# mLSTM heads of a three-block kernel: the scaling of the head values moves from VectorE to ScalarE

### What is the reference?

```python
def head_rmsnorm(h, w):
    nh, dh = h.shape[1], h.shape[3]
    y = h * lax.rsqrt(jnp.mean(h * h, axis=-1, keepdims=True) + EPS)
    return y * w.astype(jnp.float32).reshape(1, nh, 1, dh)

# in mlstm_chunkwise, for each chunk of 64 tokens
        h = num / jnp.maximum(jnp.abs(den), jnp.exp(-m_t))[..., None]

# in mlstm_mixer
    hh = mlstm_chunkwise(q, k, v, jnp.swapaxes(i_pre, 1, 2), jnp.swapaxes(f_pre, 1, 2))
    hh = merge_heads(head_rmsnorm(hh, norm_w)).astype(h.dtype) * jax.nn.sigmoid(o)
    return hh @ w_out
```

### What does the change do?

ScalarE gets a function, divided(h), that waits for the divisor of a head and writes the scaled values from PSUM to TS. It runs in slots 2 to 7, behind the exponentials and ahead of the high part of that slot, and again for heads 6 and 7 behind the slots. The squares of a head follow in the same slot as its scaling, one slot sooner than before. VectorE's m_divide stops at the reciprocal, and VectorE waits for head_out ahead of gate_heads and behind the last two heads.

```diff
+            def divided(h):
+
+                act.wait_ge(divisor_set, h + 1)
+                d = dcol[:, 8 + 2 * (h % 2):10 + 2 * (h % 2)]
+                for i in range(TT):
+                    ins = act.activation(TS[:, i, 128 * h:128 * h + 128], ps[:, m_bank_o(h), 256 * i:256 * i + 128],
+                                         ACT.Identity, scale=d[:, i:i + 1])
+                ins.then_inc(head_out, 1)
+
             def squares_of(h):
 
                 act.wait_ge(head_out, h + 1)
@@
                 if slot == M_HEADS - 1:
                     root(8)
+                if 2 <= slot < M_HEADS:
+                    divided(slot - 2)
                 take(M_SLOTS_ACT[slot])
-                if slot >= 3:
-                    squares_of(slot - 3)
+                if 2 <= slot < M_HEADS:
+                    squares_of(slot - 2)
             features_high(vec[:, V_MNORM:V_MNORM + 8], (0,))
-            squares_of(M_HEADS - 2)
-            squares_of(M_HEADS - 1)
+            for h in (M_HEADS - 2, M_HEADS - 1):
+                divided(h)
+                squares_of(h)
             root(8, 8)
@@
                 d = dcol[:, 8 + 2 * (h % 2):10 + 2 * (h % 2)]
-
+                at_least(dve, head_out, h - 1)
                 link(dve.scalar_tensor_tensor(d, ps[:, bank, 128:512:256], -1.0, ecol[:, :, h], ALU.mult, ALU.max))
                 link(dve.tensor_tensor(d, ps[:, bank, 128:512:256], d, ALU.max))
-                link(dve.reciprocal(d, d))
-                for i in range(TT):
-                    ins = dve.tensor_scalar(TS[:, i, 128 * h:128 * h + 128], ps[:, bank, 256 * i:256 * i + 128],
-                                            d[:, i:i + 1], None, ALU.mult)
-                both(ins, head_out, h + 1)
+                dve.reciprocal(d, d).then_inc(divisor_set, 1)
 
             def gate_heads(c):
 
                 dve.wait_ge(ogs_set, c + 1)
+                dve.wait_ge(head_out, 4 * c + 4)
@@
             m_divide(M_HEADS - 2)
             m_divide(M_HEADS - 1)
+            dve.wait_ge(head_out, M_HEADS)
             dve.sem_inc(heads_done, 1)
```

More of the change, by code:

```diff
@@ L337, in build @@
         dve_first, act_first = sem("dve_first"), sem("act_first")
-        head_out = sem("head_out")
+        head_out, divisor_set = sem("head_out"), sem("divisor_set")
         tile_low, kv_in = sem("tile_low"), sem("kv_in")
```

### Where does the old version spend its time?

One profiled execution on the slowest core, in us unless ns is written; L12 is line 12 of the kernel. 1 busy time (PEld: TensorE's weight loads), 2 busy tenths in 40 slices (PEclk: granted clock), 3 DMA queues, 4 the chain that ended last, 5 costly groups with the idle time before them and its releaser, 6 DMA issues.

```text
span 1418.2 us, 20572 instructions
## 1 busy us (share of the span) xinstructions
PE 1379.7 (97%) x8062; PEld 1169.2 (82%) x8062; DVE 1140.2 (80%) x1300; ACT 785.5 (55%) x856; POOL 6.3 (0%) x9
## 2 busy tenths in 40 slices
PE   5998999999999999999999999999999999999999
PEld 4987898998897878788788888787887787788887
DVE  3799997878898778989989898998887677676664
ACT  1655443335463747767777778666675433454442
POOL 0000000000000000000000000000000000000000
PEclk9999999999999999999999999999999999999999
DMA  9976698987554448999999999965454334456653
GB/s 354 352 285 222 225 354 323 328 289 254 174 173 143 174 175 271 343 355 310 342 341 324 335 351 342 331 233 181 149 178 149 119 119 159 140 177 215 196 160 111
DMA packets 200467, 345.89 MB, mean 244 GB/s; under 512 B 10592, under 2 KB 89024, under 8 KB 196288
## 3 DMA queue, kind: packets, MB, share of 16 engines
q1 hardware_dynamic: 193392, 338.71, 69.8%
q10 hardware_dynamic: 6992, 6.02, 1.4%
HBM read 343.66 MB, written 1.05 MB: 243 GB/s over the span
## 4 chain that ended last, share of the span: by engine, by line
PE 79%; DVE 12%; issue 4%; ACT 3%; DMA 1%; SPq 1%; DVEq 0%; ACTq 0%
PE ps L1504 20%; PE ps L1506 19%; PE ps L1505 19%; PE ps L1572 5%; DVE wlo L2506 4%; PE ps L1574 3%; ACT whi L695 2%; PE ps L2066 1%; DMA Z<-in_ada_w 1%; PE ps L1609 1%; PE ps L2309 1%; DVE Z L3000 1%; PE ps L2349 1%; DVE acc L2521 1%; PE ps L1550 1%
## 5 line engine op out<-in xcount | busy, mean ns | idle before, releaser
L2506 DVE TENSOR_TENSOR wlo<-raw,whi 128x2048 fp32r<-128x2048 f32 (+2 forms) x195 | 425.1, 2190 | 75.5 <-ACT whi L695 68.0
L695 ACT ACTIVATE whi<-raw 128x2048 fp32r<-128x2048 f32 (+2 forms) x195 | 357.6, 1836 | 222.4 <-PE ps L1506 186.0
L1504 PE MATMUL ps<-whi,AHL 128*128 128x512 f32 (+1 forms) x816 | 321.6, 394 | 6.2 <-DVE wlo L2506 3.3
L1505 PE MATMUL ps<-wlo,AHL 128*128 128x512 f32 (+1 forms) x816 | 312.1, 382 | 0.0
L1506 PE MATMUL ps<-whi,AHL 128*128 128x512 f32 (+1 forms) x816 | 311.9, 382 | 0.0
L1504 PEld LDWEIGHTS ps<-whi,AHL 128*128 128x128 f32 x816 | 153.8, 189 | 44.8 <-DVE wlo L2506 11.2
L1506 PEld LDWEIGHTS ps<-whi,AHL 128*128 128x128 f32 x816 | 153.6, 188 | 28.2
L1505 PEld LDWEIGHTS ps<-wlo,AHL 128*128 128x128 f32 x816 | 154.0, 189 | 24.6
L1504 PE MATMUL ps<-whi,HH 128*128 128x512 f32 x432 | 171.5, 397 | 1.1 <-DVE HL L3592 0.6
L1506 PE MATMUL ps<-whi,HL 128*128 128x512 f32 x432 | 168.4, 390 | 0.0
L1505 PE MATMUL ps<-wlo,HH 128*128 128x512 f32 x432 | 168.3, 390 | 0.0
(11 more groups left out here) (428 smaller groups left out, 1905.6 us busy)
## 6 DMA issues: line engine op xcount, KB each, us to landing
raw<-in_w_in SPq DMA_DIRECT2D x26, 1024.0 KB, 5.1
raw<-in_ada_w SPq DMA_DIRECT2D x25, 1024.0 KB, 6.8
raw<-in_moe_w_up SPq DMA_DIRECT2D x24, 1024.0 KB, 7.2
raw<-in_h_w_in SPq DMA_DIRECT2D x16, 1024.0 KB, 5.5
raw<-in_moe_w_gate SPq DMA_DIRECT2D x16, 1024.0 KB, 7.7
raw<-in_moe_w_down SPq DMA_DIRECT2D x16, 1024.0 KB, 6.4
acc<-in_moe_w_down SPq DMA_DIRECT2D x16, 1024.0 KB, 7.8
Z<-in_ada_w SPq DMA_DIRECT2D x14, 1024.0 KB, 6.9
```

Source lines behind the costliest of these rows:

```text
L695: act.activation(whi[:, h, 0:n], w.at[s][:, 0:n], ACT.Copy).then_inc(w_hi, 1)
L1504: pe.matmul(o, sh, mh, start=first, stop=False)
L1505: pe.matmul(o, sh, ml, start=False, stop=False)
L2506: dve.tensor_tensor(wlo[:, h, 0:n], w.at[s][:, 0:n], whi[:, h, 0:n].bitcast(fp), ALU.subtract)\
```

### What were the times without the change?

| what | value |
|---|---|
| time, median of 3 | 1420.89 us |
| the profiled execution: its own time, and its span | 1420.01 us, 1418.2 us |
| TensorE busy | 1379.7 us (97%) |
| VectorE busy | 1140.2 us (80%) |
| ScalarE busy | 785.5 us (55%) |
| mean granted TensorE clock | 0.996 |
| busy in 100 to 110 us: TensorE, VectorE, ScalarE | 10.00, 9.69, 6.37 us |
| busy in 110 to 120 us: TensorE, VectorE, ScalarE | 9.34, 9.55, 5.23 us |
| busy in 120 to 130 us: TensorE, VectorE, ScalarE | 8.72, 8.95, 7.77 us |

### What was predicted before the run?

It took handoffs among three engines, VectorE nearly full, and a 97% busy TensorE carrying delays to the end. Terms 2.8 - 0.7 + 0.3 = 2.4 us later gave 1423.3 us, with 8 chances in 10 for 1420.6 to 1426.0.

### Faster or slower?

New time over old: 1.0024, so close to no change.

| what | before | after |
|---|---|---|
| time, median of 14 runs each | 1420.38 us | 1424.29 us |
| ratio, 95% interval | | 1.0024 [1.0017, 1.0031], or 3.4 us |
| profiled execution: span | 1418.2 us | 1420.4 us |
| VectorE busy | 1140.2 us | 1135.5 us |
| ScalarE busy | 785.5 us | 790.5 us |

The means of the 14 runs lie 3.4 us apart, as the ratio says, and the medians 3.9 us; the text goes by the ratio. The work moved as written: in the profile VectorE lost 4.7 us and ScalarE gained 5.0 us. The kernel became slower by a quarter of a per cent.

The account below looks back on a forecast made before the run.

Parts of the forecast that it names:

- Step 1: Slot 2: ScalarE waits for head 0's divisor, the output gate starts near 105.4 us, TensorE's fifth half unit begins 2.8 us late.
- The pair of activations: ScalarE's two scaling activations per head, started back to back, in place of VectorE's two scalings: about 0.55 us.
- Step 2: Later TensorE waited 0.7 us for a low part; relieved VectorE has it ready sooner, so 0.7 us comes back.
- Step 3: Exponentials 5 and 6 about 2.0 us late; slot 6's scaling ahead of gate and head 7's exponential adds 0.3 us net.
- That this lateness comes from the wait for the banks: Late exponentials derived from TensorE's 2.8 us late start, awaiting banks the gate frees, less 0.7 us: about 2.0 us.
- Behind the slots ... nothing: Behind the slots VectorE waits for ScalarE's last scaling, which takes back what VectorE saved: no net change.
- Carried to the end by a busy TensorE: The 2.4 us sum reaches the program's end undiminished, because TensorE is 97% busy: 1423.3 us.

### Why was the prediction nearly right in size, and where its steps failed?

The forecast was 1423.3 us, a loss of 2.4 us; 1424.29 us was measured, a ratio of 1.0024 or 3.4 us. Main cause: the scaling and the squares were put into the slot in which the divisor is made. ScalarE takes its work in the order of the program, so it stood waiting for VectorE (3.03 us in slot 2), and the reading of the output gate's banks, the high parts and the exponentials behind the wait came late. Two kernels show it. With all scalings left on ScalarE but each moved one slot later, where the divisor is already made, and the squares back in their old places, the kernel took 1419.64 us against 1419.59 before, ratio 0.9999 [0.9990, 1.0007]. With the kernel before and only its squares one slot sooner, the ratio was 1.0017 [1.0008, 1.0027]. The place costs; the moved work costs nothing that the runs can tell from zero.

- Step 1, TensorE's fifth half unit of the gate 2.8 us late, because its banks are read late: right. It started at 106.62 us in place of 103.83, a wait of 2.53 us. The forecast of the gate's start, 105.4 us, is 0.2 us more than its own terms add up to (103.92 + 0.55 + 0.73); it came at 105.49. The pair of activations, put at 0.55 us, took 0.62 us.
- Step 2, 0.7 us given back, because a low part is ready sooner: right. The wait of 0.66 us before half unit 6 was gone, and this unit was late by 1.9 us.
- Step 3, the exponentials of heads 5 and 6 about 2.0 us late, and 0.3 us more in slot 6: the end point was right, the parts only roughly. The exponential of head 5 was 2.8 us late, that of head 6 1.85 us, and slot 6 added 0.6 us, so that of head 7 started 2.45 us late (125.23 against 122.78).
- That this lateness comes from the wait for the banks: half of it. With the gate read ahead of the first scaling that wait was gone, and the exponential of head 7 was still 1.25 us late, by ScalarE's own order: it waited 1.73 and 1.19 us for divisors. TensorE then waited 4.36 us for the scaling of head 5, its clock was at half, and the ratio stayed at 1.0023. The two delays overlap, and taking away the bank wait alone gained nothing that the ratio shows.
- "Behind the slots ... nothing": this is the step that failed. It left out that TensorE may write the values of head 7 only when head 5 has been scaled out of the same bank. The chosen order put this scaling behind the exponential of head 7 and a table load of 1.28 us. TensorE waited 2.75 us in place of 1.13, and after that its granted clock was 0.50, the 1.2 GHz level, in 130 to 132 us: two fp32 matmuls (four rows of the trace) took 3.53 us in place of 1.88. With six idle matmuls put into the wait they took 1.88 us again, and the out projection started 1.33 us sooner. That is the 1.3 us between the lateness of 2.45 us at the exponential of head 7 and of 3.75 us at the out projection.
- The same step was too low a second time, where it let VectorE's wait for the last scaling take back just what VectorE saved. VectorE waits 1.86 us for ScalarE's scaling of head 7 before its next low part, and the second group of transposes, in the out projection, is 0.42 us later still. The same 0.42 us shows in the kernel with the scalings one slot later, whereas the kernel with only the squares moved has 0.05 us.
- Carried to the end by a busy TensorE: nearly. Of 4.2 us, 0.55 us are absorbed where ScalarE waits for a weight transfer at about 383 us. The remaining 3.6 us agree with the 3.4 us of all runs.

The sum that the traces give is 2.45 + 1.3 + 0.4 - 0.55 = 3.6 us. That the time fell inside the range, 1.0 us above the forecast, was in part luck: two terms set at zero, 1.3 and 0.4 us, were small, and one that was left out worked the other way.

What stays open: scaling head 5 ahead of the root brought the out projection 0.84 us sooner in the trace, and the total did not show it (1.0030 [1.0018, 1.0041], six runs). One trace cannot say whether the clock fell elsewhere in those runs. Their granted clock was 0.9942 on average, no higher than the 0.9945 of the changed kernel over its 14 runs, against 0.9954 and 0.9957 over 18 and 31 runs of the kernel before. And how the 2.45 us would divide between the banks and ScalarE's order has no single answer, as the two overlap.

### What carries over to other kernels?

Before work goes to an idle engine, look up in the timeline when its input is made and what stands behind it in that engine's order; here ScalarE had room for the work, and waiting for its input ahead of other work cost 3.4 us. Follow every buffer that the moved work frees, up to the last head, where an unrelated table load may stand ahead of it. Two delays that overlap must be taken away together: with the wait for the banks removed alone, the ratio was 1.0023 in place of 1.0024.

### What did the runs show of the hardware?

- TensorE's granted clock fell behind some waits and not behind others of nearly the same length. Behind 2.75 us at 128 us it fell in the changed kernel. Near 530 us all eight profiled kernels wait at the same place. In the kernel before, the clock was 0.77 in 534 to 538 us, behind a wait of 2.55 us, and in the changed kernel 1.00 behind one of 2.70 us. Over the eight it fell behind waits of 2.14 to 2.73 us in five, and not behind 2.70 to 2.82 us in three: the length of the wait alone did not decide. One such fall moved the rest of the program by 1.3 us, so a difference of 1 or 2 us between two profiled spans may be only this. The Trainium skill, "TensorE: Matmul & The Clock Gate", Part 1, calls the warm-up at the start of a kernel run-variable. What varies here is a fall in the middle of the program.
- Part of the spread between executions goes with the clock: of 31 runs of the kernel before, the fastest, 1417.66 us, had a mean granted clock of 0.998, the slowest, 1422.80 us, 0.994.
- In the kernel with the gate read ahead of the first scaling, TensorE was idle from 122.5 to 126.87 us. The clock fell within that time, and it was 0.50 in each 2 us from 126 to 132 us. These are its windows (columns: busy us and count of TensorE, its weight loads, VectorE, ScalarE, GpSimd; then the granted clock, the DMA share, GB/s):

```profile
124.00:126.00 2.00, 0.00 (x0) 0.00 (x0) 0.56 (x1) 1.94 (x3) 0.00 (x0) 0.85 0.00 0
126.00:128.00 2.00, 1.13 (x5) 1.13 (x6) 1.53 (x6) 1.61 (x8) 0.00 (x0) 0.50 0.00 0
```

- The switch from the exponential to the square root cost 1.28 us of table load, and the root followed it at once: from the end of the exponential at 125.97 us to the root at 127.28 us it is 1.31 us. The Trainium skill, "ScalarE: Activation LUTs", What ACT_TABLE_LOAD costs, gives about 1283 ns for the load, which agrees, and about 1380 ns of drain on top, which this trace does not show; here the measurement decides. The scaling (Identity) right behind the root, at 127.39 us, needed no load.
